# Down-projection weights two units at a time, in 16 KB rows

**Profiler page.** How to read it: one execution, slowest core, us unless ns; L and a number is a source line. 1 busy time by engine, 2 the same in 40 slices (tenths; PEclk the granted TensorE clock), 3 DMA queues, 4 the chain that set the end, 5 groups by cost and what they waited for, 6 DMA issues and landing times.

```text
span 842.5 us, 7063 instructions; the slowest of 8 cores (835.3 to 842.5 us)
## 1 busy us (share of the span) xinstructions
PE 674.7 (80%) x2552; PEld 412.1 (49%) x2552; DVE 560.2 (66%) x469; ACT 320.1 (38%) x335; POOL 5.0 (1%) x18
## 2 busy tenths in 40 slices
PE   4979976997798999697777768657778788887876
PEld 1643333386657784132455545334455554454453
DVE  3677766676377683417778776776666866666675
ACT  2441011041311210004274446345556665556563
POOL 1000000000000000000000000000000000000000
PEclk9859988898998999999698898898999999999999
DMA  8999999999999999999999999999999999999996
GB/s 268 337 342 347 332 333 343 341 341 321 340 338 341 335 336 344 334 336 338 338 340 338 334 339 335 336 336 328 341 337 338 339 340 338 336 339 336 335 334 235
DMA packets 39096, 280.53 MB, mean 333 GB/s; under 512 B 4371, under 2 KB 4499, under 8 KB 5142
## 3 DMA queue, kind: packets, MB, share of 16 engines
q1 hardware_dynamic: 38752, 279.72, 98.5%
q10 hardware_dynamic: 310, 0.36, 0.1%
HBM read 279.54 MB, written 0.52 MB: 332 GB/s over the span
## 4 chain that ended last, share of the span: by engine, by line
DMA 70%; PE 16%; DVE 8%; ACT 3%; issue 2%; SPq 0%; ACTq 0%; DVEq 0%
DMA raw<-w_ada 24%; DMA raw<-w_dn 21%; DMA raw<-w_up 17%; DVE acc L659 5%; PE ps L1093 4%; DMA raw<-w_uk 2%; DMA raw<-w_wo 2%; PE ps L949 2%; DVE split L839 2%; PE ps L975 2%; ACT split L524 1%; PE ps L937 1%; DMA raw<-w_uv 1%; PE ps L1146 1%; DMA work_q<-pos 1%
## 5 line engine op out<-in xcount | busy, mean ns | idle before, releaser
L839 DVE TENSOR_TENSOR split<-raw,split 128x2048 fp32r<-128x2048 f32 x111 | 253.8, 2292 | 116.4 <-ACT split L524 116.2
L524 ACT ACTIVATE split<-raw 128x2048 fp32r<-128x2048 f32 x111 | 211.7, 1912 | 166.0 <-DMA raw<-w_up 96.6
L659 DVE SCALAR_TENSOR_TENSOR acc<-raw,csil,acc 128x1024 f32<-128x1024 f32 x169 | 217.0, 1284 | 63.6 <-DMA raw<-w_ada 57.6
L1146 PE MATMUL ps<-split,h_parts 128*128 128x512 f32 x192 | 90.1, 469 | 61.5 <-DVE split L839 58.5
L1146 PE MATMUL ps<-split,small 128*128 128x512 f32 x256 | 105.2, 411 | 41.3 <-DVE split L839 41.0
L1147 PE MATMUL ps<-split,small 128*128 128x512 f32 x256 | 100.2, 391 | 0.0
L1146 PEld LDWEIGHTS ps<-split,h_parts 128*128 128x128 f32 x192 | 42.3, 221 | 93.2 <-issue 51.9
L1147 PE MATMUL ps<-split,h_parts 128*128 128x512 f32 x192 | 84.9, 442 | 0.0
L1146 PEld LDWEIGHTS ps<-split,small 128*128 128x128 f32 x256 | 48.0, 187 | 68.7 <-issue 60.2
L975 PE MATMUL ps<-raw,feat 128*128 128x512 f32 x128 | 65.3, 657 | 0.0
L1164 PE MATMUL ps<-raw,feat 128*64 128x512 f32 x128 | 58.4, 598 | 0.0
(11 more groups left out here) (176 smaller groups left out, 549.8 us busy)
## 6 DMA issues: line engine op xcount, KB each, us to landing
raw<-w_ada SPq DMA_DIRECT2D x95, 1024.0 KB, 9.8
raw<-w_up SPq DMA_DIRECT2D x64, 1024.0 KB, 9.3
raw<-w_dn SPq DMA_DIRECT2D x64, 1024.0 KB, 9.2
raw<-w_wo SPq DMA_DIRECT2D x16, 1024.0 KB, 9.1
raw<-w_uq SPq DMA_DIRECT2D x6, 1024.0 KB, 8.8
feat<-xt SPq DMA_DIRECT2D x4, 1024.0 KB, 12.2
raw<-w_cq SPq DMA_DIRECT2D x4, 1024.0 KB, 32.9
raw<-w_ckv SPq DMA_DIRECT2D x4, 1024.0 KB, 33.0
```

What stands on the lines that cost most here:

```text
L524: A(parts_of(x)[0], src, ACT.Copy).then_inc(hi_done, 1)
L659: op_ = V.scalar_tensor_tensor(out=to, in0=src[:, k], scalar=csil[:, 0, row:row + 1], in1=to, op0=ALU.mult, op1=ALU.add)
L839: V.tensor_tensor(low, src, high.bitcast(F32), ALU.subtract).then_inc(lo_done, 1)
L1146: M(o, st, low[:, cols], start=first, stop=False)
```

**Timings so far.**

| | before |
|---|---|
| time, median of 3 runs | 857.44 us (853.14 to 858.62) |
| span of the profiled execution, slowest core | 842.5 us (cores 835.3 to 842.5) |
| busy: TensorE / VectorE / ScalarE | 80% / 66% / 38% |
| moved by DMA | 280.53 MB in 39096 packets, mean 333 GB/s |
| queue of SyncE, share of 16 engines | 98.5% |

**Reference program.**

```python
D_MODEL, SEQ, MLP_HIDDEN = 2048, 512, 8192
def squared_relu_mlp(h, w_up, w_down):              # w_up 2048x8192, w_down 8192x2048, f32
    return jnp.square(jax.nn.relu(h @ w_up)) @ w_down
def sublayer(x, c_act, w_ada, b_ada, g_pre, g_post, fn):
    shift, scale, gate = jnp.split(c_act @ w_ada + b_ada, 3, axis=-1)
    h = rmsnorm(x, g_pre) * (1 + scale[:, None, :]) + shift[:, None, :]
    return x + gate[:, None, :] * rmsnorm(fn(h), g_post)
```

**Modification.** In chunks 0 to 14 down units 0 and 1 of a chunk, and units 2 and 3, come as one transfer of 2 MB. The 256 rows of `w_down` under a pair are dealt out so that partition p gets rows 2p and 2p + 1, which lie side by side in memory: 16 KB in each partition, into two neighbouring ring places. Chunk 15 keeps single transfers of 8 KB rows, with the same dealing of rows. The ring is entered at place 1 instead of 0, so that no pair lies across its end. A pair waits for both places to have been read, and one semaphore count stands for both units. To match the new dealing, `hidden` takes every second column of the up result as the stationary operand.

```diff
+TWIN = {x for x in ORDER if x[0] == "dn" and x[1] % 2 == 0 and x[1] < 4 * CHUNKS - 4}
+def slot_of(u):
+    return (u + 1) % RAW
+def landings():
+    count, where = [0] * RAW, {}
+    for u, x in enumerate(ORDER):
+        lead = u
+        if x[0] == "dn" and x[1] % 2 and ORDER[u - 1] in TWIN:
+            lead = u - 1
+        else:
+            count[slot_of(u)] += 1
+        where[x] = (slot_of(lead), count[slot_of(lead)])
+    return where
+LANDS = landings()
...
+    def source(x):
+        kind, i = x
+        if kind != "dn":
+            return units[kind][i]
+        two = units[kind][i - i % 2:i - i % 2 + 2].rearrange("u p n -> (u p) n").rearrange("(p u) n -> p u n", u=2)
+        if x in TWIN:
+            return two
+        return two[:, i % 2, :]
...
+    def woven(v):
+        return v.rearrange("p (b m k) -> p b k m", b=2, k=2)
...
     def filled(eng, x):
-        u = AT[x]
-        eng.wait_ge(raw_full[u % RAW], 16 * (u // RAW + 1))
-        return raw[:, u % RAW, :]
+        slot, count = LANDS[x]
+        eng.wait_ge(raw_full[slot], 16 * count)
+        return raw[:, slot_of(AT[x]), :]
...
         for u, x in enumerate(ORDER):
-            if u >= RAW:
-                read(sp, ORDER[u - RAW])
+            if LANDS[x][0] != slot_of(u):
+                continue
+            for v in range(u, u + (2 if x in TWIN else 1)):
+                if v >= RAW:
+                    read(sp, ORDER[v - RAW])
             if u >= AT["uq", 0]:
                 filled(sp, ORDER[u - FLYING])
-            src = units[x[0]][x[1]]
+            src = source(x)
+            if x in TWIN:
+                sp.dma_start(raw[:, slot_of(u):slot_of(u) + 2, :], src).then_inc(raw_full[slot_of(u)], 16)
+                continue
...
-                op_ = M(ps[:, c % 2, k * OWN:(k + 1) * OWN], up_rows[:, c % 2, k * P:(k + 1) * P], two_eye[:], start=True, stop=True)
+                op_ = M(ps[:, c % 2, k * OWN:(k + 1) * OWN], woven(up_rows[:, c % 2, :])[:, k // 2, k % 2, :], two_eye[:], start=True, stop=True)
```

More of the change, by code:

```diff
@@ L146 @@
 HALVED = ORDER[-1]
+TWIN = {x for x in ORDER if x[0] == "dn" and x[1] % 2 == 0 and x[1] < 4 * CHUNKS - 4}
[12 more added lines that the diff above has]
+LANDS = landings()
+assert all(slot_of(AT[x]) < RAW - 1 for x in TWIN)
 def trunk(nc, xt, x_own, pos, mask, params, kv_gain, units, out):
@@ L326, in _ @@
         for u, x in enumerate(ORDER):
-            if u >= RAW:
-                read(sp, ORDER[u - RAW])
+            if LANDS[x][0] != slot_of(u):
[3 more added lines that the diff above has]
+                    read(sp, ORDER[v - RAW])
             if u >= AT["uq", 0]:
                 filled(sp, ORDER[u - FLYING])
-            src = units[x[0]][x[1]]
+            src = source(x)
+            if x in TWIN:
+                sp.dma_start(raw[:, slot_of(u):slot_of(u) + 2, :], src).then_inc(raw_full[slot_of(u)], 16)
+                continue
             if x != HALVED:
-                sp.dma_start(raw[:, u % RAW, 0:src.shape[1]], src).then_inc(raw_full[u % RAW], 16)
+                sp.dma_start(raw[:, slot_of(u), 0:src.shape[1]], src).then_inc(raw_full[slot_of(u)], 16)
             else:
@@ L336, in _ @@
                     half = slice(1024 * k, 1024 * k + 1024)
-                    sp.dma_start(raw[:, u % RAW, half], src[:, half]).then_inc(half_full[k], 16)
+                    sp.dma_start(raw[:, slot_of(u), half], src[:, half]).then_inc(half_full[k], 16)
         for n in (0, 2):
@@ L1229, in late_gate @@
                 filled(pe, x)
-            src = raw[:, AT[x] % RAW, :]
+            src = raw[:, slot_of(AT[x]), :]
             for k in (0, 1):
```

**Effect.** New time over old: 1.0172, so slower.

| | before | after |
|---|---|---|
| time, median of 4 runs each | 856.29 us (853.14 to 858.62) | 872.42 us (869.48 to 873.16) |
| ratio to before, 95% interval | | 1.0172 (1.0141 to 1.0202) |

The change costs 1.72%, or 0.0172 x 856.29 = 14.7 us. The ratios in this text are the recorded ones; the plain quotient of two medians comes out up to 0.0016 higher (here 872.42 / 856.29 = 1.0188) and lies inside each interval. A ratio leaves out runs in a slower state of the chip, of which there is one, named where it stands. The profiled execution of after took 873.16 us. The page of its profile says that the same bytes moved in fewer packets, and more slowly. The stretch at fault is seen in the slices: up to slice 20 the rate is much as before, and from slice 21 on, where the first chunk's pairs end, it lies between 285 and 337 GB/s.

What follows compares the result with a forecast made beforehand. The prediction took the stream of weights to bound the kernel where the change acts. A rate higher by 1 to 2% over about 187 us of down transfers saved about 3 us, with nothing added for the refill: 854.5 us, between 847 and 862.

Steps and rivals of the forecast that it cites:

- bound by the weight stream: MLP stage: DMA engines busy for a share of 0.99 to 1.00 at 336 to 337 GB/s, SyncE waiting for landings.
- nothing idle is left between transfers: MLP weight stream: engines already full, a unit's 9.2 us to landing being three transfers' worth of 3.1 us each.
- the refill: Starting the next units behind a chunk's second pair, with one unit (3.1 us) queued; the 854.5 us forecast includes no loss.
- the strongest counter-case: Behind each chunk's second pair: unevenly finishing engines lose 0.7 us at 15 chunks, giving 868 us; slower by over 1%: chance 0.13.
- longer rows: 60 of 64 down units, about 187 us of stream: half the rows raise the rate by 1 to 2%, about 3 us.
- the later landing of a pair's first half: Down pairs: first unit lands 3.1 us later than alone; last four down units come singly, so no lag at the end.
- the step-2 weight load: On TensorE, busy for 80.33 of 100 us there: some ns more for each load, hidden behind the transfers.

**Why the prediction was wrong.**

The main cause of the measured 1.72% is the start rule that the change left alone. The kernel starts a transfer when the unit three places back in the order has landed. With single units, two units (2 MB) are then still queued. For the second unit behind a chunk's second pair, "three places back" is the first half of that pair, which lands only with the second half; at that moment one unit (1 MB) is left in the queue. In 14 chunks the queue then runs dry for a moment: at one of these places the profile after has 188 and 131 GB/s in two successive microseconds instead of some 337. At the end of chunk 13 a whole pair (2 MB) is queued instead, and there no microsecond had under 262 GB/s. With the kernel before changed in nothing but that one later start, in 15 chunks, the time rose by 1.84% (1.59 to 2.09%). With the pairs kept at 8 KB rows and that unit started earlier, the ratio to before was 1.0006 (0.9991 to 1.0022); with 16 KB rows and the earlier start it was 1.0050 (1.0023 to 1.0078).

Point by point:

- That the MLP stage is bound by the weight stream: right. Before, the DMA engines were busy for 0.99 to 1.00 of it, and the three kernels that took 1.6 to 1.8% longer moved 306 to 332 GB/s there instead of 336 to 337.
- That nothing idle is left between transfers, so that the refill adds nothing to the sum: this is the step that failed. Full engines were a property of the start rule, and the change altered what the rule does. The prediction had found the place, but as the strongest counter-case, 0.7 us at each of 15 chunks or 10.5 us in all, within a chance of 0.13 for slower; its sum put the refill at nothing. It came at 14.7 us, at 14 places; the one place worked out lost about 1.05 us. Its reason was that the engines were full and that a unit, in the median, lands 9.2 us after its start, three transfers of 3.1 us each. But the landing of a transfer is that of its last engine. In the profile after, the 16 parts of one chunk's second pair landed between 468.31 and 470.54 us, so the first engines were already over 2 us into the one unit queued; the first part of that unit landed at 470.87. The new transfers, started at 470.60, brought the rate back only at about 473 us.
- That longer rows would lift the rate by 1 to 2%, about 3 us: not seen. With the queue kept filled, the kernel with 16 KB rows stood at 1.0050 (1.0023 to 1.0078) and the one with 8 KB rows at 1.0006: no gain, and perhaps half a per cent of loss. With the late start kept, 8 KB rows took 1.0157 (1.0132 to 1.0182), against the 1.0172 (1.0141 to 1.0202) of the change itself with 16 KB rows: the two intervals overlap.
- That the later landing of a pair's first half leaves no lag: right as far as measured, by the 1.0006 of the pairs alone.
- That the step-2 weight load (every second column of the up result as the stationary operand) hides: its price is small. The median load of the turn went from 192 to 196 ns, and was 192 ns again in the two kernels that read neighbouring columns, so the 128 loads cost 0.5 us more of TensorE time in a stage that waits for weights.

The 128 KB store of the profile before took 2.4 us from its start to its landing. On this row the Trainium skill bears, in "DMA: Bandwidth & Descriptors", section "Anatomy of one DMA — SWDGE (gpsimd) path": a transfer has a fixed part of about 2.0 us whatever its size, for setup and for handling its completion. The page states it for another issuing path, but the store agrees in size. The same page of the Trainium skill, under "Measured", has 341 GB/s for a transfer of 1 MB and 425 for one of 16 MB on a core alone. By these figures 2 MB transfers should have gained; here they did not (1.0006). That fits the share of 0.99 to 1.00 before the change: with two and more transfers queued, the engines had no idle time that a larger transfer could save.

Still open: where the half per cent of the kernel with 16 KB rows and early start comes from. It is no slower stream on the average core: over the nine runs in its ratio the cores' spans average 835.7 us, over the ten runs with 8 KB rows and the early start 835.9 us. But its slowest and its fastest core lie 9.9 us apart in the mean of the runs, against 4.7 us, and the slowest core sets the time. What drives the cores apart is not shown: the rows, the re-dealt singles of the last chunk and the step-2 load were not tried apart.

**What to carry to other kernels.**

A rule that limits transfers in flight by counting units must be recounted, in bytes still queued at the moment of each start, whenever the size of a transfer changes: two units (2 MB) queued kept the engines busy here, one (1 MB) did not, whatever the rows. Where the DMA share of the stage was already 1.00, larger transfers had nothing to win (1.0006), and with the old start rule they lost 1.6 to 1.7%. Merge transfers only together with the start rule, and look for dips in one-microsecond windows: over a long stretch the share fell merely to 0.96 or 0.98 here.

**What the runs showed of the hardware.**

A landing has a width. In the profile after, the 16 parts of one 2 MB transfer landed over 2.2 us (468.31 to 470.54 us), over two thirds of the 3.1 us that a 1 MB unit takes. The pairs did not bring this about: in the profile before, the 16 parts of a 1 MB unit of the MLP landed over 1.9 to 3.7 us, 2.6 us in the median of 128 units. There 2 MB queued covered it. Median landing times don't show this.

Close to a dry place the rate of a core can rise far above its usual 337 GB/s: it was 377 GB/s for the three microseconds ahead of the dip after the change (468 to 471 us). This fits a neighbour that stands dry just then and leaves its share of the memory to the other, and would explain why long stretches with dry places still reach 319 GB/s. The profile after speaks for it: cores 1, 3, 5 and 7 average 385 to 401 GB/s in the three microseconds ahead of their 14 dry places and 305 to 312 six to eight behind them, and cores 0, 2, 4 and 6 have it the other way round, 342 to 353 ahead and 380 to 396 behind. The cores' records have no common zero of time, and no run tried it, so it is not shown. On this bears "HBM Reference" of the Trainium skill, section "Specifications (TRN2)": two cores share one memory of about 716 GB/s, some 358 for each. The undisturbed 336 to 342 GB/s lie just below that.
